# Linear-attention heads with token matrices of 304 columns and alternating 64-row products

### Which function is being tuned?

```python
kk = kk / jnp.maximum(jnp.linalg.norm(kk, axis=-1, keepdims=True), 1e-12)
k_h = (k.astype(f32) * (1.0 + (a - 1.0) * k_a.astype(f32))).reshape(hs)
...
b_h = kk * a.reshape(hs)

def step(S, inp):
    r_t, w_t, k_t, v_t, kk_t, b_t = inp
    s_kk = jnp.einsum('bhvk,bhk->bhv', S, kk_t)
    S = (S * w_t[:, :, None, :] - s_kk[..., None] * b_t[:, :, None, :]
         + v_t[..., None] * k_t[:, :, None, :])
    return S, jnp.einsum('bhvk,bhk->bhv', S, r_t)
```

### Which lines change?

The token matrices are stored as 304 columns per head instead of 3 x 128, the third tile being 48 rows by 48 columns. Products write, read and load only these; masks, copies and additions go over 304 columns instead of 384. The 64-row products of the two heads are issued alternately, tile by tile, where before all of one head came ahead of the other's. The memsets of the padding of the features are replaced by memsets of the third tile's place in four PSUM tensors and a stored identity of 304 columns. Right-hand sides of 128 features keep their width. The products of the state chain keep their shapes, as do the moves of rows between PSUM and SBUF.

```diff
-        X, XT, _, X4, X4T, T0, X2, X2T, T1, OFF, LkT = (
-            slot(n).rearrange("p (h t c) -> p h t c", h=2, t=3) for n in range(11))
+            slot(n)[:, 0:2 * N].rearrange("p (h c) -> p h c", h=2) for n in range(11))
...
-        mats = lambda bank, h: bank[:, h, 0:3 * P].rearrange("p (t c) -> p t c", t=3)
+        mats = lambda bank, h: bank[:, h, 0:N]
+        thirds = lambda bank, h: bank[:, h, 0:3 * P].rearrange("p (t c) -> p t c", t=3)
...
+    wide = (P, P, N - 2 * P)
+    cols_of = lambda t: slice(t * P, t * P + wide[t])
...
                     def three(bank, h, lhs, rhs):
                         for t in range(3):
-                            mm = pe.matmul(bank[:, h, t * P:t * P + P], lhs(t), rhs(t), start=True, stop=True)
+                            mm = pe.matmul(bank[0:wide[t], h, cols_of(t)], lhs(t), rhs(t), start=True, stop=True)
                         return mm
+                    def strips(bank, lhs, rhs, names):
+                        for t in range(3):
+                            for h, r in heads:
+                                mm = pe.matmul(bank[0:wide[t], h, cols_of(t)], lhs[r, cols_of(t)], rhs[r, cols_of(t)],
+                                               start=True, stop=True)
+                                if t == 2 and names:
+                                    done(mm, names[h])
+
+                    def columns(bank, h, lhs, rhs):
+                        for t in range(3):
+                            n = wide[t]
+                            mm = pe.matmul(bank[0:n, h, t * P:t * P + P], lhs[0:n, h, cols_of(t)], rhs[0:n, h, t, :],
+                                           start=True, stop=True)
+                        return mm
...
-                    for h, r in heads:
-                        three(pA, h, feat(bT_, r), feat(KT_, r))
-                        done(three(pB, h, feat(KT_, r), feat(bT_, r)), f"pairs{h}")
+                    strips(pA, bT_, KT_, ())
+                    strips(pB, KT_, bT_, ("pairs0", "pairs1"))
...
-                    for h, r in heads:
-                        done(three(pC, h, feat(kT_, r), feat(KT_, r)), f"lk{h}")
+                    strips(pC, kT_, KT_, ("lk0", "lk1"))
...
-                    for h, r in heads:
-                        dve(f"mk{h}")
-                        done(three(pM, h, feat(bT_, r), feat(RT_, r)), f"mixb{h}")
+                    dve("mk1")
+                    strips(pM, bT_, RT_, ("mixb0", "mixb1"))
...
-                        done(three(pB, h, sq(T1, h), sq(KL, h)), f"a1_{h}")
+                        done(columns(pB, h, T1, KL), f"a1_{h}")
...
-                    mask = lambda which: masks[:, which, :, :]
-                    one3 = ident[:].rearrange("p (o d) -> p o d", o=1).to_broadcast([P, 3, P])
+                    mask = lambda which: masks[:, which, :]
```

More of the change, by code:

```diff
@@ L492, in rwkv_masks @@
     which = [-half * (s < t), -half * (s > t), (whole - half) * (s < t), whole * (s < t), whole * (s <= t)]
-    return np.stack(which).transpose(2, 0, 1, 3).astype(np.float32)
+    return np.stack(which).transpose(2, 0, 1, 3).reshape(P, 5, 3 * P)[:, :, 0:N].astype(np.float32)
 M_XT, M_X, M_OFF, M_LT, M_LE = range(5)
@@ L501, in rwkv @@
     with ExitStack() as st:
-        masks = st.enter_context(nc.sbuf_tensor("rw_masks", [P, 5, 3, P], F32))
+        masks = st.enter_context(nc.sbuf_tensor("rw_masks", [P, 5, N], F32))
         seqmask = st.enter_context(nc.sbuf_tensor("rw_seqmask", [P, B], F32))
@@ L518, in rwkv_heads @@
     NH = 8
-    N3 = 3 * P
+    wide = (P, P, N - 2 * P)
+    cols_of = lambda t: slice(t * P, t * P + wide[t])
     heads = ((0, slice(0, HD)), (1, slice(HD, P)))
@@ L535, in rwkv_heads @@
         df = sb("df", [P, 3, N])
-        rkv = sb("rkv", [P, 3, N3])
+        rkv = sb("rkv", [P, 3, N])
+        one3 = sb("one3", [P, N])
         xx = sb("xx", [P, 2, N])
@@ L540, in rwkv_heads @@
         dec, decb, inv = sb("dec", [P, N]), sb("decb", [P, N]), sb("inv", [P, N])
-        KT_, RT_, kT_, bT_ = sb("K", [P, N3]), sb("R", [P, N3]), sb("k", [P, N3]), sb("b", [P, N3])
+        KT_, RT_, kT_, bT_ = sb("K", [P, N]), sb("R", [P, N]), sb("k", [P, N]), sb("b", [P, N])
         cs = sb("colsj", [P, 10])
@@ L548, in rwkv_heads @@
         X, XT, _, X4, X4T, T0, X2, X2T, T1, OFF, LkT = (
-            slot(n).rearrange("p (h t c) -> p h t c", h=2, t=3) for n in range(11))
+            slot(n)[:, 0:2 * N].rearrange("p (h c) -> p h c", h=2) for n in range(11))
         WU = slot(2).rearrange("p (t a c) -> p t a c", t=3, a=2)
-        MkT, MbT, KL, A1 = X, XT, X2, X2T
+        MkT, MbT = X, XT
+        KL, A1 = (slot(n).rearrange("p (h t c) -> p h t c", h=2, t=3) for n in (6, 7))
         GS, bx, ux, G, vx = (arena[:, at_ * P:(at_ + n) * P].rearrange("p (c d) -> p c d", d=P)
@@ L554, in rwkv_heads @@
         rows = sb("rows", [P, 4, 3, P])
-        QT = sb("QT", [P, N3])
+        QT = sb("QT", [P, N])
         state = sb("state", [P, 10, P])
@@ L567, in rwkv_heads @@
         link, ss_loaded, stored = cx.sem("rh_link"), cx.sem("rh_ss_loaded"), cx.sem("rh_stored")
-        masks_in = cx.sem("rh_masks_in")
+        masks_in, cleared = cx.sem("rh_masks_in"), cx.sem("rh_cleared")
         assert nc.sbuf_base <= SBUF_END - 4 * (P + 8 * 10 + 8 * N + 3 * 8 * N + 32 + RWC * B + 248)
@@ L596, in three @@
                         for t in range(3):
-                            mm = pe.matmul(bank[:, h, t * P:t * P + P], lhs(t), rhs(t), start=True, stop=True)
+                            mm = pe.matmul(bank[0:wide[t], h, cols_of(t)], lhs(t), rhs(t), start=True, stop=True)
                         return mm
-                    feat = lambda q, r: (lambda t: q[r, t * P:t * P + P])
-                    sq = lambda q, h: (lambda t: q[:, h, t, :])
+                    def strips(bank, lhs, rhs, names):
[11 more added lines that the diff above has]
+                        return mm
+                    sq = lambda q, h: (lambda t: q[0:wide[t], h, cols_of(t)])
                     def turn_rows(bank, srcs, name):
@@ L606, in turn_rows @@
                                 at_ = (n * 3 + t) * P
-                                mm = pe.transpose(bank[:, at_ // 512, at_ % 512:at_ % 512 + P],
-                                                  src[:, t * P:t * P + P], ident[:])
+                                mm = pe.transpose(bank[0:wide[t], at_ // 512, at_ % 512:at_ % 512 + P],
+                                                  src[:, cols_of(t)], ident[:])
                         done(mm, name)
@@ L616, in _ @@
                     if i == 0:
+                        pe.wait_ge(cleared, 4)
                         norms(0).then_inc(normed, 1)
@@ L633, in _ @@
                         act("y", i - 1)
-                    for h, r in heads:
-                        done(three(pM, h, feat(kT_, r), feat(RT_, r)), f"mixk{h}")
+                    strips(pM, kT_, RT_, ("mixk0", "mixk1"))
                     for h, r in heads:
@@ L658, in _ @@
                         for t in range(3):
-                            mm = pe.matmul(pA[:, h, t * P:t * P + HD], LkT[:, h, t, :], rows[:, 3, t, r],
+                            n = wide[t]
+                            mm = pe.matmul(pA[0:n, h, t * P:t * P + HD], LkT[0:n, h, cols_of(t)], rows[0:n, 3, t, r],
                                            start=True, stop=True)
@@ L663, in _ @@
                         dve(f"kl{h}")
-                        done(three(pB, h, sq(T1, h), sq(KL, h)), f"a1_{h}")
+                        done(columns(pB, h, T1, KL), f"a1_{h}")
                     for h, r in heads:
                         act(f"a1_{h}")
-                        done(three(pA, h, sq(OFF, h), sq(A1, h)), f"z2_{h}")
+                        done(columns(pA, h, OFF, A1), f"z2_{h}")
                     for h, r in heads:
                         dve(f"z2_{h}")
-                        done(three(pB, h, sq(T1, h), sq(KL, h)), f"wu{h}")
+                        done(columns(pB, h, T1, KL), f"wu{h}")
                     for h, r in heads:
                         for t in range(3):
-                            pe.matmul(pY[r, t * P:t * P + P], rows[:, 3, t, r], MkT[:, h, t, :],
+                            pe.matmul(pY[r, cols_of(t)], rows[0:wide[t], 3, t, r], MkT[0:wide[t], h, cols_of(t)],
                                       start=t == 0, stop=False, skip_group_check=True)
@@ L683, in _ @@
                         for t in range(3):
-                            mm = pe.matmul(pS[r, t * P:t * P + P], WU[:, t, 0, r], MbT[:, h, t, :],
+                            mm = pe.matmul(pS[r, cols_of(t)], WU[0:wide[t], t, 0, r], MbT[0:wide[t], h, cols_of(t)],
                                            start=t == 0, stop=True, skip_group_check=True)
@@ L688, in _ @@
                     for q in range(2):
-                        mm = pe.matmul(pB[:, q, :], WU[:, 2, 0, :], bx[:, 4 * q:4 * q + 4, :].rearrange("p b d -> p (b d)"),
```

(28 more changed lines are left out.)

### What did one profiled run look like?

One profiled execution on the slowest core, in us unless ns is written; L12 is line 12 of the kernel. 1 busy time (PEld: TensorE's weight loads), 2 busy tenths in 40 slices (PEclk: granted clock), 3 DMA queues, 4 the chain that ended last, 5 costly groups with the idle time before them and its releaser, 6 DMA issues.

```text
span 3012.0 us, 46648 instructions
## 1 busy us (share of the span) xinstructions
PE 2774.3 (92%) x18745; PEld 2436.4 (81%) x18745; DVE 1870.7 (62%) x3205; ACT 1105.6 (37%) x1396; POOL 211.8 (7%) x280
## 2 busy tenths in 40 slices
PE   2999979999995885979999999999999999999997
PEld 1899978787873443979999999888889999877785
DVE  3564446656656652668999898676665544444555
ACT  2322221111112432344444433555555533333442
POOL 0000000000003101000000011111121100100000
PEclk7999989898897677989999999999999999999998
DMA  2434420000005516534444445899998867776553
GB/s 112 150 134 155 160 93 12 12 12 23 12 12 164 207 41 228 210 114 165 174 177 173 166 178 194 320 338 338 332 347 319 317 243 270 261 279 245 196 195 129
DMA packets 144509, 542.87 MB, mean 180 GB/s; under 512 B 25386, under 2 KB 43411, under 8 KB 113075
## 3 DMA queue, kind: packets, MB, share of 16 engines
q1 hardware_dynamic: 104754, 400.33, 36.9%
q0 software_dynamic: 25728, 104.09, 9.9%
q10 hardware_dynamic: 13824, 35.66, 3.0%
HBM read 523.12 MB, written 16.80 MB: 179 GB/s over the span
## 4 chain that ended last, share of the span: by engine, by line
PE 48%; DVE 10%; issue 1%; ACT 1%; DMA 0%; SPq 0%; ACTq 0%; DVEq 0%
PE px_bank L255 11%; PE px_bank L256 11%; PE px_bank L257 11%; PE px_pair L255 4%; PE px_pair L257 4%; PE px_pair L256 4%; DVE px_w_r L2513 3%; PE px_pair L2356 2%; PE px_pair L2393 1%; DVE px_arena_top L2562 1%; DVE px_arena_bi L2567 0%; DMA px_w<-in_w_o 0%; DVE px_arena_chosen L2625 0%; DVE px_arena_hit L2617 0%; DVE px_arena_hit L2608 0%
## 5 line engine op out<-in xcount | busy, mean ns | idle before, releaser
L2513 DVE TENSOR_TENSOR px_w_r<-px_w,px_wh 128x2048 fp32r<-128x2048 f32 x287 | 657.5, 2291 | 515.8 <-ACT px_wh L2137 512.5
L2137 ACT ACTIVATE px_wh<-px_w 128x2048 fp32r<-128x2048 f32 x287 | 549.8, 1916 | 937.3 <-PE px_bank L257 760.6
L255 PE MATMUL px_bank<-pe_high_r,px_wh 128*128 128x256 f32 (+1 forms) x2560 | 735.1, 287 | 25.3 <-DVE pe_low_r L2439 14.4
L256 PE MATMUL px_bank<-pe_low_r,px_wh 128*128 128x256 f32 (+1 forms) x2560 | 733.3, 286 | 0.0
L257 PE MATMUL px_bank<-pe_high_r,px_w_r 128*128 128x256 f32 (+1 forms) x2560 | 729.0, 285 | 0.0
L255 PEld LDWEIGHTS px_bank<-pe_high_r,px_wh 128*128 128x128 f32 x2560 | 487.4, 190 | 42.1 <-issue 25.9
L256 PEld LDWEIGHTS px_bank<-pe_low_r,px_wh 128*128 128x128 f32 x2560 | 486.3, 190 | 0.0
L257 PEld LDWEIGHTS px_bank<-pe_high_r,px_w_r 128*128 128x128 f32 x2560 | 483.9, 189 | 0.0
L255 PE MATMUL in_acc<-mixT_r,in_wh 128*128 128x304 f32 x784 | 240.1, 306 | 41.5 <-DVE in_w_r L416 41.5
L256 PE MATMUL in_acc<-x_inT_r,in_wh 128*128 128x304 f32 x784 | 238.2, 304 | 0.0
L257 PE MATMUL in_acc<-mixT_r,in_w_r 128*128 128x304 f32 x784 | 237.0, 302 | 0.0
(11 more groups left out here) (488 smaller groups left out, 4130.5 us busy)
## 6 DMA issues: line engine op xcount, KB each, us to landing
px_w<-in_peer_u SPq DMA_DIRECT2D x128, 1024.0 KB, 4.9
px_w<-in_peer_v SPq DMA_DIRECT2D x128, 1024.0 KB, 5.7
in_w<-in_w_in SPq DMA_DIRECT2D x49, 1024.0 KB, 4.8
px_w<-in_peer_wq SPq DMA_DIRECT2D x16, 1024.0 KB, 4.8
px_lay_u_x<-x_rows ACTq DMA_DIRECT2D x32, 512.0 KB, 7.0
px_arena_u_x<-x_rows ACTq DMA_DIRECT2D x32, 512.0 KB, 7.1
px_w<-in_w_o SPq DMA_DIRECT2D x15, 1024.0 KB, 4.8
pq_pages<-in_kv_pages SPq DMA_DIRECT2D x32, 256.0 KB, 6.8
```

Of the source, the lines that this page charges most:

```text
L255: pe.matmul(out, w_high, high, start=start, stop=False, skip_group_check=True)
L256: pe.matmul(out, w_high, low, start=False, stop=False, skip_group_check=True)
L2137: act.activation(w_high[t % 2][:], w[t % SL][:], ACT.Copy).then_inc(raised, 1)
L2513: v.tensor_tensor(w_low[t % SL][:], w[t % SL][:], w_high[t % 2][:], ALU.subtract) \
```

### How long did it take before?

| what | value |
|---|---|
| time, median of 3 (lowest to highest) | 3005.49 us (3003.96 to 3005.81) |
| profiled execution: its time, its span | 3013.71 us, 3012.0 us |
| PE busy in the span | 2774.3 us (92%) |
| DVE busy | 1870.7 us (62%) |
| ACT busy | 1105.6 us (37%) |
| PE busy, 565.58 to 622.00 us (one turn) | 53.97 of 56.42 us |
| DVE busy in the same stretch | 34.65 us |
| granted TensorE clock in the same stretch | 0.89 |

### What did the forecast say?

TensorE's products were taken to be on the path in the eight head turns: about 2 us saved at half clock plus about 3 at full, 5 us a turn, 40 for eight, giving 2965 us (range 2948 to 2984).

### What happened to the run time?

Slower: a run takes 9.2% more time than it did.

The change made the kernel slower: 3292.21 us median (3267.09 to 3322.59, four runs) against 3005.65 us before, a ratio of 1.0919 (95% interval 1.0887 to 1.0951). DVE and ACT are about as busy as before; PE is busy 315.6 us longer.

What follows compares the result with a forecast made beforehand.

Steps and rivals of the forecast that it cites:

- 304 columns, 0.79 of 384: Products in the head turns: most narrow by up to a fifth, as 304 columns are 0.79 of 384.
- the 3.77 us of squarings: Second stretch of a turn, at clock 0.50: TensorE busy throughout, 0.8 us to be gained.
- the 64-row products of the two heads overlap: First 6.01 us of a turn: all should overlap by turns; overlapped and narrowed, TensorE's part falls to about 3 us.
- the masks shrink from 0.56 to 0.47 us: VectorE's masks after the first products, which the next products wait for; with them about 2.4 us of gain.
- the clock rises at the same moment as before: In each turn: work pulled ahead then runs at half speed, so of 3.2 us gained about 2 remain.
- the 26 us at full clock: The 14.02 us and 11.97 us stretches before the state chain: 12% shorter, about 3 us a turn.
- the state chain keeps its shapes: Last 20.65 us of a turn: shapes kept, so its time should not move.
- The named way to the other side: Short waits keep clock at 0.50 through the 14.02 us, about 11 us longer a turn: about 3053 us; slower 0.03.

### Why was the prediction wrong?

The prediction was 2965 us (2948 to 2984), 95% for faster; measured were 3292.21 us for 3005.65. The main cause: the narrowed products keep TensorE's clock down. Through the eight turns of head pairs TensorE ran at a mean granted clock of 0.52 instead of 0.89. The phase took 767.5 us instead of 459.6, while time multiplied by clock stayed about level (399 us for 409). The clock is lost in two places, each of which alone makes the kernel before slower:

- **The third tile's 48 rows in the 22 groups of three products a turn.** With nothing changed but their contraction (48 rows for 128 in the third tile) the kernel before took 3197.84 us for 3009.98. Where tiles of 128x128 and of 48 rows follow one another, TensorE's weight loads pause for 0.22 to 0.23 us at each change (at clock 0.50): a group of three grew from 1.26 to 1.87 us at equal clock, and the clock stayed at 0.50 through long stretches of the turns. With the changed kernel's same products arranged for fewer such changes of shape the clock rose in the squarings, and the kernel took 3150.74 us.
- **The six 512-wide products of the sample tokens a turn, over 48 rows.** With these alone narrowed the kernel before took 3084.47 us for 3014.58: the clock fell from 1.00 to 0.50 behind the first two of them in the state chain, though PE was busy without a break. With these alone put back to 128 rows the changed kernel took 3217.85 us.

As an estimate, if the two added up they would cost 187.9 + 69.9 = 257.8 of the 286.6 us; the rest was not traced to single products.

The Trainium skill says on the page "TensorEngine Tiling (Array Packing)", under Tiling Modes, that a change of the tiling mode drains TensorE. The traces agree, with a gap of 0.23 us ahead of the 48x48 weights. The Trainium skill's page "TensorE: Matmul & The Clock Gate" says under "What's actually happening" that "the default state is throttled, and activity releases the throttle", judged by how busy PE has been. In these traces PE's busy share in the profile is no measure of that: 744.66 of 767.50 us busy at a mean clock of 0.52.

Point by point:

- **That 304 columns, 0.79 of 384, shorten the products nearly in proportion.** Wrong, and the step at which the sum failed even at equal clock: three products of one head took 1.48 us for 1.26 at clock 0.50, so the 3.77 us of squarings, where 0.8 us were to be gained, became 4.42. With the wide tiles first and the narrow ones behind them a head's three groups took 1.93 us at full clock, 1.93 / 3 = 0.64 us a group, for 0.67 us before: a twentieth, not a fifth.
- **That the 64-row products of the two heads overlap when they go by turns.** Right. The alternation alone, at full width, took 2998.05 us, 0.9958 of before; six products of both heads took 1.28 us. The size was off: the first 64-row products of a turn (pairs and lk) went from 6.01 to 4.44 us where about 3 us were forecast. Three times 1.28 us are already 3.84, and the pause at the narrow third tile comes on top (1.47 us for six products).
- **That the masks shrink from 0.56 to 0.47 us.** Right: 470 ns. It brought little, as TensorE was busy for nearly all of these stretches (4.43 of 4.44 and 4.42 of 4.42 us).
- **That the clock rises at the same moment as before, and the 26 us at full clock then shrink by 12%.** Wrong, and the step that decided: 14.02 and 11.97 us became 25.73 and 27.09 at clock 0.50.
- **That the state chain keeps its shapes and should not move.** Wrong, and misread from the diff: the sample tokens' products in that chain went from 128 to 48 contracted rows (the description ahead of the prediction says as wrongly that the chain's shapes stay). It went from 20.65 to 35.34 us.
- **The named way to the other side: the clock stays at 0.50 through the 14.02 us, about 3053 us, with a chance of 3% for slower.** The right kind of cause, but for the wrong reason (short waits; TensorE was idle for 22.8 us of the phase, before for 30.5) and mis-sized: the loss was taken for one stretch of the turn, and it held in all of it, with 40.6 us lost in the turn that the windows show (97.02 us for 56.42).

What stays open: why a 48-row product lowers the clock, by the fewer rows at work or by the change of tile shape that it brings, was not fully separated. In the squarings the changes of shape count, as the same products with fewer changes let the clock rise. In the state chain they do not explain it alone: in the kernel before, products over 32 and over 128 rows follow one another there, and its clock was 1.00 for 17.65 us on end. Whether narrower columns with all 128 rows kept would gain was not tried.

### What carries over to other kernels?

Trimming padding from a matmul pays only if the time it takes falls, so look first whether the smaller operand changes the tile shape: 48 rows between tiles of 128 made three products slower (1.48 for 1.26 us). Read the granted clock beside the busy share in every stretch, and where a change thins or breaks up the products of a stretch, price it once with the stretch at half clock to its end; zeros that fill the rows can be cheaper than their absence (3217.85 us with 128 rows in six products a turn, 3292.21 with 48). Products of 64 rows on the two halves of the array are worth issuing by turns at unchanged shapes, for a small gain (2998.05 for 3009.98 us).

### What did the runs show of the hardware that was not expected?

- TensorE can be busy for hundreds of microseconds by its records and stay at the lower clock: 744.66 of 767.50 us busy at a mean of 0.52.
- Four records of 512 columns took the same 3.78 us over 48 and over 128 rows at clock 0.50, but only behind those over 128 rows did the clock rise to 1.00. In the kernel before, with 48 rows put in their place, it fell from 1.00 behind such records.
- One 48-row tile among two of 128x128 costs more than the tile itself: the group took 1.05 us at full clock, for 0.67 us with three full tiles.
- Changes between products over 32 and over 128 rows did not lower the clock by themselves: in the state chain of the kernel before it was 1.00 for 17.65 us on end across them.
